# Folding the tokens of a 512-point Fourier mixer: 256 frequencies summed, 256 written as mirrors

## The chip, the cores and the metric

The kernel runs on one core of a Trainium2 chip. The metric is device time in microseconds (us) of one execution. Five engines work side by side: TensorE (PE) multiplies matrices into PSUM, VectorE (DVE) and ScalarE (ACT) read PSUM and write SBUF, GpSimd (POOL) works in SBUF, and SyncE (SP) issues most of the DMAs. Each engine takes its instructions in program order, and semaphores tie them together.

## The reference

Two layers; each has a token mixer of three branches (differential attention, grouped-query attention, Fourier mixing) and a mixture of experts (PEER). The change lies in the Fourier branch alone:

```python
FOURIER_GROUPS = 4
FOURIER_GROUP_DIM = 128
...
def fourier_mix(z):
    f = jnp.fft.fft2(z.astype(jnp.float32), axes=(1, 3), norm='ortho')
    return jnp.real(f).astype(z.dtype)
...
    d_o = diff_attention(dq, dk_att, dv_att, lam)
    g_o = gqa_attention(gq, gk_att, gv_att).reshape(b, s, GQA_WIDTH)
    f_o = fourier_mix(fz.reshape(b, s, FOURIER_GROUPS, FOURIER_GROUP_DIM)).reshape(b, s, FOURIER_WIDTH)
    branches = jnp.stack([d_o, g_o, f_o], axis=2)
    y = jnp.einsum('bsnc,ncd->bsnd', branches, lp['w_branch'])
```

There are two sequences: 128 context tokens (one tile of 128 rows) and 512 latent tokens (four tiles). Each has four groups of 128 channels, and the real part of the 2-D transform over tokens and channels is kept: Re = C_ch·(C_tok·z) − S_ch·(S_tok·z), with C and S the cosine and sine matrices.

## The kernel before, in words

Everything is unrolled by hand inside a loop over the two layers. The order on each engine is the order in which the code is written in that engine's block (`block.sync`, `block.tensor`, `block.scalar`, `block.vector`, `block.gpsimd`); no scheduler moves anything. Counting semaphores are waited for with `layer_at(l, per_layer, n)`, the n-th signal of this layer.

A layer begins with the input projections, eleven steps `project(0)` to `project(10)`, each of five token tiles. ScalarE copies each result out of PSUM and signals `z_ready`; the last two projections leave the Fourier input in `z[:, 1, tile, channel]` (tile 0 context, tiles 1 to 4 latent). VectorE adds the modulation columns that arrive between projections (`mod_add(4)`, `mod_add(5)`).

Then comes the Fourier stage, in five steps k:

- `dft_tokens(k)` on TensorE. Step 0 is the context tile, all four groups. Steps 1 to 4 are a group each of the latent tokens: the channels' tokens stand still in the array, and the 512-point cosine and sine matrices stream through, 512 columns for each of four token tiles. These two matrices (1 MB each) are slots `DFT` and `DFT + 1` of the weight stream that SyncE loads into `ring`. The results fill banks 4 and 5 and are signalled by `f1_full`.
- ScalarE copies the two banks to `acs` (`dft_out1`, signal `f1_ready`).
- `dft_channels(k)` on TensorE adds the channel transform of the cosine part and of the sine part into bank 6 or 7 (signal `f2_full`). It stands behind `dft_tokens(k + 1)`.
- ScalarE copies the result into `fT`, split over two token groups (`dft_out2`, signal `f2_ready`).

After step 4 TensorE waits for the last `f2_ready` and starts the attention with `scores(0)` and `scores(1)`. VectorE waits for the last `f2_full` (and `kv_stored`), takes `maxima(0)` and `maxima(1)` of the scores, and ScalarE takes the exponentials (`exps(0)`), for which it loads another activation table. The Fourier result `fT` itself is read only later, when the three branches are merged.

Of the kernel before, what the change touches and what calls it, by code (L numbers as in the profile page):

```python
# [35 lines left out]
P = 128  # L36
# [7 lines left out]
COLS = (3 * P, 2 * P)  # L44
# [9 lines left out]
RING = 4  # L54
SLOT = 2048
DFT = 27

# [43 lines left out]
N_F = 5  # L101
# [77 lines left out]
def trunk(nc, weights, u_rows, v_rows, consts, x_in, cond, bcol, rows, lnrows, cache_k, cache_v, x_wait,  # L179
          y, new_dk, new_dv, new_gk, new_gv, gate_matrix, gate_splits):  # L180
    ctx = ExitStack()
    with ctx:
# [89 lines left out]
        acs, _ = at("acs", [2, 2, 512], tmp_at)  # L272
# [181 lines left out]
        f2_ready = sem("f2_ready")  # L454
        lam_sum = sem("lam_sum")
# [136 lines left out]
        def _(sp):  # L592
            def load(l, n):
                sp.dma_start(slot_at(n),
                             weights[bass.ds(l * PER_LAYER + n, 1)].rearrange("o p f -> (o p) f")
                             ).then_inc(slot_full[POSITION[n]], 16)
# [193 lines left out]
        def _(pe):  # L790
# [34 lines left out]
            with pe.Fori(0, LAYERS) as l:  # L825
# [102 lines left out]
                def dft_tokens(k):  # L928
                    if k >= 1:
                        pe.wait_ge(f1_ready, layer_at(l, N_F, k))  # L930
# [5 lines left out]
                    else:  # L936
                        g = k - 1
                        for b in range(2):
                            if k == 1:
                                wait_slot(pe, l, DFT + b)  # L940
                            w = ring[:, (DFT + b) % RING, :].rearrange("p (t n) -> p t n", t=4)
                            last = group(bank(4 + b), [(z[:, 1, 1 + t, g * P:g * P + P], w[:, t, :]) for t in range(4)])
                    last.then_inc(f1_full, 1)

                def dft_channels(k):
# [3 lines left out]
                    b = 6 + k % 2  # L949
                    if k == 0:  # L950
                        pe.wait_ge(modc_ready, layer_at(l, 4, 4))
                        a = acs[:, 0, :, :].rearrange("p a (g n) -> p (a g) n", n=256)
                        rc, rs = a[:, :, 0:P], a[:, :, P:256]
                    else:
                        rc, rs = acs[:, k % 2, 0, :], acs[:, k % 2, 1, :]
                    group(bank(b), [(const[:, C_COS:C_COS + P], rc),
                                    (const[:, C_NSIN:C_NSIN + P], rs)]).then_inc(f2_full, 1)
# [6 lines left out]
                pe.wait_ge(f2_ready, layer_at(l, N_F, N_F))  # L964
# [63 lines left out]
                scores(0)  # L1028
                scores(1)
# [316 lines left out]
        def _(act):  # L1346
# [23 lines left out]
            with act.Fori(0, LAYERS) as l:  # L1370
# [96 lines left out]
                def dft_out1(k):  # L1467
                    act.wait_ge(f1_full, layer_at(l, N_F, k + 1))

                    nc.scalar.copy(acs[:, k % 2, :, :].rearrange("p a n -> p (a n)"),  # L1470
                                   PS[:, 2048:3072]).then_inc(f1_ready, 1)

                def dft_out2(k):
                    act.wait_ge(f2_full, layer_at(l, N_F, k + 1))
                    src = bank(6 + k % 2)
                    if k == 0:
                        nc.scalar.copy(fT[0][:, :, 0:P], src.rearrange("p (g n) -> p g n", g=4)).then_inc(f2_ready, 1)
                    else:
                        n = COLS[0] - P
                        nc.scalar.copy(fT[0][:, k - 1, P:P + n], src[:, 0:n])  # L1480
                        nc.scalar.copy(fT[1][:, k - 1, :], src[:, n:4 * P]).then_inc(f2_ready, 1)

                dft_out1(0)
                for k in range(1, 5):
                    dft_out1(k)
                    dft_out2(k - 1)
                dft_out2(4)
# [310 lines left out]
        def _(dve):  # L1798
# [14 lines left out]
            with dve.Fori(0, LAYERS) as l:  # L1813
# [140 lines left out]

                mod_add(4)
                mod_add(5)
                dve.wait_ge(kv_stored, 64 * (l + 1))
                dve.wait_ge(f2_full, layer_at(l, N_F, N_F))
# [525 lines left out]
def constants(np):  # L2484
# [12 lines left out]
    for layer in range(LAYERS):  # L2497
# [10 lines left out]
    dft = [(g(ang) / np.sqrt(f(4 * P))).astype(np.float32).reshape(4, P, 4 * P).transpose(1, 0, 2).reshape(P, SLOT)  # L2508
           for g in (np.cos, np.sin)]
# [3 lines left out]
def weight_stream(np, w_mod, w_in, w_branch, w_out, peer_wq, peer_subkeys, peer_u, peer_v, dft):  # L2513
# [7 lines left out]
    for l in range(LAYERS):  # L2521
# [8 lines left out]
        s[DFT], s[DFT + 1] = dft  # L2530
# [80 lines left out]
```

## Time and profile before

| | us |
|---|---|
| median of 3 runs | 4509.51 |
| lowest and highest run | 4505.32, 4511.68 |
| span of the profiled execution, first to last instruction | 4504.7 |
| PE busy in that span | 4049.5 (90%) |
| DVE, ACT, POOL busy | 3416.7, 1589.4, 1932.0 |

The time of the profiled execution is not listed apart from its span. The span lies 0.6 us below the lowest of the three runs and 4.8 us below their median, so what lies around it is at least some tenths of a microsecond. Times in the rows further down count from the start of the span. Layer 0 goes through its Fourier stage from about 269 to 309 us, layer 1 from about 2494 to 2534 us.

### The profile page before, as it was taken

How to read it: one execution, taken by the hardware profiler on the slowest of the kernel's cores; microseconds unless marked ns; L12 is line 12 of the kernel's file. 1: busy time of each engine (PE TensorE's matmuls, PEld its weight loads, DVE VectorE, ACT ScalarE, POOL GpSimd, SP SyncE). 2: the span in 40 equal slices, each digit the busy share in tenths (PEclk: the TensorE clock that was granted, in tenths of full speed). 3: DMA queues.
4: the chain of work that ended last, by engine and by line, in shares of the span. 5: the costliest groups of instructions: out<-in, count | busy, mean ns of one | idle time of the engine just before them, and what ended most of it. 6: DMA issues, size and time to landing. Idle time of an engine off the chain costs nothing.

```text
span 4504.7 us, 67455 instructions
## 1 busy us (share of the span) xinstructions
PE 4049.5 (90%) x23798; PEld 3562.2 (79%) x23798; DVE 3416.7 (76%) x6088; ACT 1589.4 (35%) x2620; POOL 1932.0 (43%) x1099
## 2 busy tenths in 40 slices
PE   5999999766899999999869999997569999999996
PEld 4967889755898888988769577897558988899885
DVE  2417246889899999999953362478989999999998
ACT  2237222256433332333232462223663333323331
POOL 1210310000688777877622003000008877688774
PEclk7999999978999999999979999998889999999998
DMA  5320665434999999999834116553469999999996
GB/s 211 148 90 1 235 226 192 171 122 163 356 403 397 395 391 378 401 394 389 329 136 157 56 62 243 201 208 138 123 203 404 402 388 395 383 385 404 390 391 245
DMA packets 345050, 1205.98 MB, mean 268 GB/s; under 512 B 27552, under 2 KB 125904, under 8 KB 278288
## 3 DMA queue, kind: packets, MB, share of 16 engines
q1 hardware_dynamic: 90224, 569.94, 32.6%
q0 software_dynamic: 151168, 552.73, 31.6%
q10 hardware_dynamic: 103456, 80.74, 5.5%
q8 instruction: 111, 1.82, 0.2%
q14 instruction: 91, 0.75, 0.1%
HBM read 1093.46 MB, written 109.84 MB: 267 GB/s over the span
## 4 chain that ended last, share of the span: by engine, by line
PE 34%; DVE 32%; POOL 9%; DVEq 9%; issue 8%; DMA 4%; ACT 3%; ACTq 0%; SPq 0%; POOLq 0%
PE PS L796 8%; PE PS L828 6%; DVE acc L2401 6%; PE PS L829 6%; PE PS L830 6%; POOL got_a L771 5%; DVE ring_lo L2371 5%; POOL got_b L771 4%; DVEq L2393 3%; DVE spare L2401 3%; DVEq L2378 3%; PE PS L800 2%; PE PS L981 2%; DMA ring<-weights 2%; DVE hT L2401 2%
## 5 line engine op out<-in xcount | busy, mean ns | idle before, releaser
L771 POOL DMA_INDIRECT got_a<-u_rows,sidx x256 | 456.7, 1784 | 1145.7 <-DMA gate_matrix<-stg 1047.9
L1666 ACT CAST ring_hi<-ring 128x2048 fp32r<-128x2048 f32 x256 | 490.0, 1915 | 1269.2 <-DMA ring<-weights 1269.2
L828 PE MATMUL PS<-hT_hi,ring_hi 128*128 128x384 f32 x2048 | 688.5, 336 | 16.1 <-ACT act_g L1754 12.7
L830 PE MATMUL PS<-hT_hi,ring_lo 128*128 128x384 f32 x2048 | 688.3, 336 | 0.0
L829 PE MATMUL PS<-hT_lo,ring_hi 128*128 128x384 f32 x2048 | 687.6, 336 | 0.0
L828 PE MATMUL PS<-ring_hi,W_hi 128*128 128x512 f32 x1536 | 607.1, 395 | 50.6 <-DVE W_lo L2387 50.5
L830 PE MATMUL PS<-ring_hi,W_lo 128*128 128x512 f32 x1536 | 604.2, 393 | 0.0
L829 PE MATMUL PS<-ring_lo,W_hi 128*128 128x512 f32 x1536 | 604.1, 393 | 0.0
L2371 DVE TENSOR_TENSOR ring_lo<-ring,ring_hi 128x2048 fp32r<-128x2048 f32 x256 | 585.8, 2288 | 19.0 <-ACT ring_hi L1666 19.0
L771 POOL DMA_INDIRECT got_b<-v_rows,sidx x256 | 429.2, 1677 | 156.1 <-DVE acc L2401 90.2
L771 POOL DMA_INDIRECT got_b<-u_rows,sidx x256 | 423.3, 1653 | 116.5 <-issue 70.7
L771 POOL DMA_INDIRECT got_a<-v_rows,sidx x256 | 390.9, 1527 | 121.6 <-issue 52.8
L828 PEld LDWEIGHTS PS<-hT_hi,ring_hi 128*128 128x128 f32 x2048 | 386.6, 189 | 22.2 <-issue 13.7
L829 PEld LDWEIGHTS PS<-hT_lo,ring_hi 128*128 128x128 f32 x2048 | 386.3, 189 | 4.8
L828 PEld LDWEIGHTS PS<-ring_hi,W_hi 128*128 128x128 f32 x1536 | 291.4, 190 | 120.6 <-DVE W_lo L2387 50.7
L830 PEld LDWEIGHTS PS<-hT_hi,ring_lo 128*128 128x128 f32 x2048 | 386.4, 189 | 0.0
L749 POOL TENSOR_TENSOR ring_lo<-ring,mhi 128x2048 fp32r<-128x2048 f32 x24 | 114.8, 4782 | 585.2 <-ACT mhi L1497 585.2
L830 PEld LDWEIGHTS PS<-ring_hi,W_lo 128*128 128x128 f32 x1536 | 291.0, 189 | 61.9
L829 PEld LDWEIGHTS PS<-ring_lo,W_hi 128*128 128x128 f32 x1536 | 291.4, 190 | 58.2
L2398 DVE SCALAR_TENSOR_TENSOR got_a<-got_a,hT 128x1024 f32<-128x1024 f32 x256 | 304.7, 1223 | 27.4 <-issue 14.9
L2398 DVE SCALAR_TENSOR_TENSOR got_b<-got_b,hT 128x1024 f32<-128x1024 f32 x256 | 302.9, 1219 | 8.4 <-DMA got_b<-u_rows,sidx 8.4
L1252 PE MATMUL PS<-ohB,ohA 128*128 128x128 f32 x1536 | 222.3, 296 | 42.9 <-ACT ohB L1698 42.7
(379 smaller groups left out, 8494.1 us busy)
## 6 DMA issues: line engine op xcount, KB each, us to landing
ring<-weights SPq DMA_DIRECT2D x420, 1024.0 KB, 7.8
G<-gate_matrix SPq DMA_DIRECT2D x128, 384.0 KB, 9.1
gate_matrix<-stg ACTq DMA_DIRECT2D x10, 4096.0 KB, 16.3
gate_splits<-mhi ACTq DMA_DIRECT2D x24, 1024.0 KB, 10.4
gate_splits<-ring_lo SPq DMA_DIRECT2D x24, 1024.0 KB, 10.0
ring_lo<-gate_splits SPq DMA_DIRECT2D x24, 1024.0 KB, 7.8
mhi<-gate_splits SPq DMA_DIRECT2D x24, 1024.0 KB, 4.8
x_wait<-x POOLq DMA_DIRECT2D x2, 2560.0 KB, 16.7
```

Source lines behind the costliest of these rows:

```text
L771: pool.indirect_dma_start(out=got[n % GB], out_offset=None, in_=u_rows[:, :] if phase % 2 == 0 else v_rows[:, :], in_offset=bass.IndirectO ...
L796: last = mm(out, a, b, start=(n == 0), stop=(n == len(pairs) - 1))
L828: mm(out, a_hi, b_hi, start=first, stop=False)
L829: mm(out, a_hi, b_lo, start=False, stop=False)
L830: return mm(out, a_lo, b_hi, start=False, stop=final)
L1252: last = mm(bank(4 + u, k * P, k * P + P), ohA[:, u, k, :], ohB[:, u, k, :], start=True, stop=True)
L1666: nc.scalar.copy(ring_hi[s][:, :], ring[:, s, :]).then_inc(hi_ready, 1)
L2371: tt(ring_lo[:, s, :], ring[:, s, :], ring_hi[s][:, :].bitcast(F32), ALU.subtract).then_inc(split_ready, 1)
L2378: dve.drain()
L2393: dve.drain()
L2398: stt(b3, b3, 1.0, hs, ALU.mult, ALU.mult, accum_out=pick16[:, c:c + 1]).then_inc(got_used, 1)
L2401: stt(sums[c % 4], b3, weight16[:, c:c + 1], sums[c % 4], ALU.mult, ALU.add).then_inc(got_used, 1)
```

## The change

For 512 tokens, cosine is even and sine odd about the half length, and adding 256 to n only changes the sign at odd frequencies. So VectorE first writes sums and differences of tokens n and n + 256 (`fold_tokens`, tile `fold`): the sums serve the even frequencies, the differences the odd ones. `dft_tokens(k)` for k of 1 to 4 then takes two token tiles in place of four, and for each parity 256 columns that hold 128 cosines and 128 sines. Of the two matrix slots only the first 512 columns are loaded (256 KB each). The result of a step is 512 wide in place of 1024, so it fits one bank, and steps take banks 4 and 5 in turn.

`dft_channels(k)` no longer adds the two parts: it writes the cosine part to the first half of bank 6 or 7 and the sine part to the second, and one more matmul of a single column puts frequency 256 in a sine column that is always zero. ScalarE copies the cosine half to `pcos`, and VectorE writes difference and sum: the frequencies below 256, and the mirrored ones, in reverse order (`frequencies`). Even and odd frequencies interleave, so each output goes to every second element. `scores(0)` is written ahead of TensorE's wait for the last `f2_ready`.

```diff
+DFT_WIDTH = 2 * 256
...
-        acs, _ = at("acs", [2, 2, 512], tmp_at)
+        acs, t = at("acs", [2, 2, 512], tmp_at)
+        fold, t = at("fold", [2, 2, 512], t)
+        pcos, t = at("pcos", [2, 256], t)
...
             def load(l, n):
-                sp.dma_start(slot_at(n),
-                             weights[bass.ds(l * PER_LAYER + n, 1)].rearrange("o p f -> (o p) f")
+                w = DFT_WIDTH if n in (DFT, DFT + 1) else SLOT
+                sp.dma_start(slot_at(n)[:, 0:w],
+                             weights[bass.ds(l * PER_LAYER + n, 1), :, 0:w].rearrange("o p f -> (o p) f")
...
                 def dft_tokens(k):
                     if k >= 1:
-                        pe.wait_ge(f1_ready, layer_at(l, N_F, k))
+                        pe.wait_ge(f1_ready, layer_at(l, N_F, max(1, k - 1)))
...
                         g = k - 1
-                        for b in range(2):
+                        if g % 2 == 0:
+                            pe.wait_ge(folded, layer_at(l, 2, g // 2 + 1))
+                        for odd in range(2):
                             if k == 1:
-                                wait_slot(pe, l, DFT + b)
-                            w = ring[:, (DFT + b) % RING, :].rearrange("p (t n) -> p t n", t=4)
-                            last = group(bank(4 + b), [(z[:, 1, 1 + t, g * P:g * P + P], w[:, t, :]) for t in range(4)])
+                                wait_slot(pe, l, DFT + odd)
+                            w = ring[:, (DFT + odd) % RING, 0:DFT_WIDTH].rearrange("p (t n) -> p t n", t=2)
+                            last = group(bank(4 + k % 2, 256 * odd, 256 * odd + 256),
+                                         [(fold[:, odd, t, g * P:g * P + P], w[:, t, :]) for t in range(2)])
...
                     if k == 0:
                         pe.wait_ge(modc_ready, layer_at(l, 4, 4))
                         a = acs[:, 0, :, :].rearrange("p a (g n) -> p (a g) n", n=256)
-                        rc, rs = a[:, :, 0:P], a[:, :, P:256]
-                    else:
-                        rc, rs = acs[:, k % 2, 0, :], acs[:, k % 2, 1, :]
-                    group(bank(b), [(const[:, C_COS:C_COS + P], rc),
-                                    (const[:, C_NSIN:C_NSIN + P], rs)]).then_inc(f2_full, 1)
+                        group(bank(b), [(c_cos, a[:, :, 0:P]),
+                                        (const[:, C_NSIN:C_NSIN + P], a[:, :, P:256])]).then_inc(f2_full, 1)
+                        return
+                    a = acs[:, k % 2, 0, :].rearrange("p (odd part n) -> p part odd n", odd=2, part=2)
+                    mm(bank(b, 0, 256), c_cos, a[:, 0, :, :], start=True, stop=True)
+                    mm(bank(b, 256, 512), c_sin, a[:, 1, :, :], start=True, stop=True)
+                    mm(bank(b, 256, 257), c_cos, a[:, 1, 0, 0:1], start=True, stop=True).then_inc(f2_full, 1)
...
                 dft_channels(4)
-                pe.wait_ge(f2_ready, layer_at(l, N_F, N_F))
...
                 scores(0)
+                pe.wait_ge(f2_ready, layer_at(l, N_F, N_F))
                 scores(1)
...
-                def dft_out2(k):
+                    if k == 0:
+                        last = nc.scalar.copy(acs[:, 0, :, :].rearrange("p a n -> p (a n)"), PS[:, 2048:3072])
+                    else:
+                        last = nc.scalar.copy(acs[:, k % 2, 0, :], bank(4 + k % 2))
+                    last.then_inc(f1_ready, 1)
+
+                def dft_cosines(k):
+
                     act.wait_ge(f2_full, layer_at(l, N_F, k + 1))
...
+                    if k >= 3:
+                        act.wait_ge(f2_ready, layer_at(l, N_F, k - 1))
+                    nc.scalar.copy(pcos[:, k % 2, :], bank(6 + k % 2, 0, 256)).then_inc(pcos_ready, 1)
...
+                def fold_tokens(n):
+
+                    cols = slice(256 * n, 256 * n + 256)
+                    dve.wait_ge(z_ready, layer_at(l, N_Z, 5 * (10 + n)))
+                    first, second = z[:, 1, 1:3, cols], z[:, 1, 3:5, cols]
+                    tt(fold[:, 0, :, cols], first, second, ALU.add)
+                    tt(fold[:, 1, :, cols], first, second, ALU.subtract).then_inc(folded, 1)
+
+                def frequencies(k):
+
+                    g, b = k - 1, 6 + k % 2
+                    dve.wait_ge(pcos_ready, layer_at(l, N_F - 1, k))
+                    c = pcos[:, k % 2, :].rearrange("p (odd n) -> p odd n", odd=2)
+                    q = bank(b, 256, 512).rearrange("p (odd n) -> p odd n", odd=2)
+                    low = fT[0][:, g, P:P + 256].rearrange("p (n odd) -> p odd n", odd=2)
+                    high = fT[1][:, g, :].rearrange("p (n odd) -> p odd n", odd=2)
+                    copy(low[:, 0, 0:1], c[:, 0, 0:1])
+                    copy(high[:, 0, 0:1], q[:, 0, 0:1])
+                    tt(low[:, 0, 1:P], c[:, 0, 1:P], q[:, 0, 1:P], ALU.subtract)
+                    tt(low[:, 1, :], c[:, 1, :], q[:, 1, :], ALU.subtract)
+                    tt(high[:, 0, P - 1:0:-1], c[:, 0, 1:P], q[:, 0, 1:P], ALU.add)
+                    tt(high[:, 1, ::-1], c[:, 1, :], q[:, 1, :], ALU.add).then_inc(f2_ready, 1)
+
                 mod_add(4)
+                fold_tokens(0)
+                fold_tokens(1)
                 mod_add(5)
+                dve.wait_ge(f2_full, layer_at(l, N_F, 1))
+                copy(fT[0][:, :, 0:P], bank(6).rearrange("p (g n) -> p g n", g=4)).then_inc(f2_ready, 1)
+                for k in range(1, 5):
+                    frequencies(k)
                 dve.wait_ge(kv_stored, 64 * (l + 1))
-                dve.wait_ge(f2_full, layer_at(l, N_F, N_F))
```

TensorE in the first steps of the stage: step 0's channels, step 2's tokens, step 1's channels (`ring` holds the matrices, `acs` the token sums, `const` the channel matrices). Each fp32 matmul listed here stands twice in the trace's counts. Before, a latent step's tokens are eight instructions of 512 columns:

```order
L796 MATMUL PS<-acs,const 128x512 [waits modc_ready,f1_ready]
L796 MATMUL PS<-acs,const 128x512
L796 MATMUL PS<-ring,z 128x512 [waits f1_ready]
L796 MATMUL PS<-ring,z 128x512 x7
L796 MATMUL PS<-acs,const 128x512 [waits f1_ready]
```

and now there are four of 256 columns, out of the folded tokens, then two of 256 columns and one of a single column for the channels:

```order
L802 MATMUL PS<-acs,const 128x512 [waits modc_ready,f1_ready]
L802 MATMUL PS<-acs,const 128x512
L802 MATMUL PS<-ring,fold 128x256 [waits f1_ready]
L802 MATMUL PS<-ring,fold 128x256 x3
L967 MATMUL PS<-acs,const 128x256 [waits f1_ready]
L968 MATMUL PS<-acs,const 128x256
L969 MATMUL PS<-acs,const 128x1
```

What moved: the step went from ten rows of 512 columns to six of 256 and one of 1; the context step keeps its two of 512.

ScalarE through the whole stage, before (`prob` is the first exponential of the attention):

```order
L1470 COPY acs<-PS 128x1024 [waits f1_full]
L1480 COPY fT_a<-PS 128x256 [waits f2_full]
L1481 COPY fT_b<-PS 128x256
L1480 COPY fT_a<-PS 128x256 [waits f2_full]
L1481 COPY fT_b<-PS 128x256
L1506 ISA
L1509 ACT_TABLE_LOAD
L1509 ACTIVATE prob,rsum<-PS,nbias 128x128 [waits mx_ready]
```

and now:

```order
L1484 COPY acs<-PS 128x512 [waits f1_full]
L1492 COPY pcos<-PS 128x256 [waits f2_full]
L1484 COPY acs<-PS 128x512 [waits f1_full]
L1492 COPY pcos<-PS 128x256 [waits f2_ready,f2_full] x2
L1518 ISA
L1521 ACT_TABLE_LOAD
L1521 ACTIVATE prob,rsum<-PS,nbias 128x128 [waits mx_ready]
```

The copies shrank to half and the second copy of a step is gone; the table load still stands right behind the last copy.

VectorE at the end of the stage, before (`nbias` is written by `maxima`):

```order
L1922 TENSOR_REDUCE modc<-PS 128x16 [waits col_full]
L1924 TENSOR_TENSOR modc<-modc,bc 128x16
L1957 REGISTER_ALU
L1969 ISA [waits f2_full,kv_stored]
L1972 TENSOR_REDUCE nbias<-PS 128x2 [waits s_full]
```

and now, from the last call of `frequencies` on:

```order
L1983 COPY fT_a<-pcos 128x1 [waits pcos_ready]
L1984 COPY fT_b<-PS 128x1
L1985 TENSOR_TENSOR fT_a<-pcos,PS 128x127
L1986 TENSOR_TENSOR fT_a<-pcos,PS 128x128
L1987 TENSOR_TENSOR fT_b<-pcos,PS 128x127
L1988 TENSOR_TENSOR fT_b<-pcos,PS 128x128
L1998 REGISTER_ALU
L2009 ISA [waits kv_stored]
L2012 TENSOR_REDUCE nbias<-PS 128x2 [waits s_full]
```

Ahead of `maxima(0)` there now stand four such groups of six instructions, where there was only a wait.

## Rows read from the trace of the kernel before

**Rows 1.** The profile's page, part 1: busy us, share of the span, instructions.

```profile
PE 4049.5 (90%) x23798; PEld 3562.2 (79%) x23798; DVE 3416.7 (76%) x6088; ACT 1589.4 (35%) x2620; POOL 1932.0 (43%) x1099
```

**Rows 2.** Busy time in stretches of layer 0; PEclk is TensorE's granted clock.

```profile
core 0: us, PE busy (x) PEld busy (x) DVE busy (x) ACT busy (x) POOL busy (x), PEclk, DMA share, GB/s
272.00:290.00 18.00, 18.00 (x42) 8.02 (x43) 0.00 (x0) 3.21 (x5) 0.00 (x0) 1.00 0.02 10
...
318.00:324.00 6.00, 5.88 (x25) 3.54 (x25) 3.24 (x12) 3.29 (x16) 0.00 (x0) 0.50 0.01 1
...
330.00:400.00 70.00, 65.65 (x516) 48.17 (x517) 50.83 (x87) 49.81 (x123) 4.51 (x1) 0.98 0.04 16
```

**Rows 3.** TensorE in order of time, both layers: start, us, what, [idle before].

```profile
268.00 1.03 PE L800 MATMUL PS<-const,mrow 128*128 128x128 f32 x8
268.87 1.89 PE L934 MATMUL PS<-const,z 128*128 128x256 f32 x8
271.94 7.13 PE L796 MATMUL PS<-ring,z 128*128 128x512 f32 x16 [1.18 <-ACT acs L1470]
278.90 1.88 PE L796 MATMUL PS<-acs,const 128*128 128x512 f32 x4
280.62 7.03 PE L796 MATMUL PS<-ring,z 128*128 128x512 f32 x16
...
308.99 0.71 PE L981 MATMUL PS<-kT,qT_a 64*128 64x128 f32 x8 [0.74 <-ACT fT_b L1481]
...
2496.77 7.13 PE L796 MATMUL PS<-ring,z 128*128 128x512 f32 x16 [1.18 <-ACT acs L1470]
```

**Rows 4.** The chain of work that ended last, layer 0: start, us, what.

```profile
271.94 36.33 PE PS L796 x84
...
308.56 0.38 ACT fT_b L1481
308.95 1.28 ACT L1509
```

**Rows 5.** ScalarE in order of time: copies, and each layer's first exponential.

```profile
248.00 0.59 ACT L1448 COPY kT<-PS 128x512 f32<-128x512 f32 x1 [2.25 <-PE PS L800]
...
268.19 0.37 ACT L1432 COPY z<-PS 128x256 f32<-128x256 f32 x1 [2.51 <-PE PS L830]
...
310.25 0.37 ACT L1509 ACTIVATE prob<-PS,nbias 128x128 f32<-128x128 f32 x1
...
2535.08 0.37 ACT L1509 ACTIVATE prob<-PS,nbias 128x128 f32<-128x128 f32 x1
```

**Rows 6.** VectorE in order of time, layer 0.

```profile
269.07 0.23 DVE L1922 TENSOR_REDUCE modc<-PS 128x16 f32<-128x64 f32 x1 [37.52 <-PE PS L800]
...
309.53 0.76 DVE L1972 TENSOR_REDUCE nbias<-PS 128x2 f32<-128x256 f32 x2 [39.99 <-PE PS L981]
...
313.63 0.35 DVE L1998 TENSOR_SCALAR oall<-PS,rinv 128x128 f32<-128x128 f32 x1 [0.34 <-PE PS L796]
313.90 0.15 DVE L1979 RECIPROCAL rinv<-rsum 128x2 f32<-128x2 f32 x1
```

**Rows 7.** VectorE, groups by line and shape, first 560 us: busy, mean ns.

```profile
L2049 DVE TENSOR_TENSOR mT_a<-PS,sg 128x384 f32<-128x384 f32 x8 | 4.5, 558 | 30.7 <-ACT sg L1561 30.7
...
L1912 DVE TENSOR_TENSOR z<-rot 128x1024 f32<-128x1024 f32 x3 | 3.7, 1226 | 0.2
...
L1910 DVE TENSOR_TENSOR rot<-z,const 128x1024 f32<-128x1024 f32 x3 | 3.7, 1218 | 0.0
...
L1867 DVE TENSOR_TENSOR lamp<-row 128x128 f32<-128x128 f32 x1 | 0.3, 276 | 0.0
...
L1872 DVE COPY lamw<-const 128x1 f32 x1 | 0.2, 153 | 0.0
```

**Rows 8.** GpSimd, its last work ahead of the stage, layer 0.

```profile
249.70 0.54 POOL L743 DMA_DIRECT2D new_gv<-V  x1
```

**Rows 9.** Waits of SP's DMA queue, first 520 us: total, times, longest.

```profile
SPq L594 <- PE PS L1024: 151.2, 1, 151.2
```

More of the change, by code:

```diff
@@ L454, in trunk @@
         f2_ready = sem("f2_ready")
+        folded = sem("folded")
+        pcos_ready = sem("pcos_ready")
         lam_sum = sem("lam_sum")
@@ L949, in dft_channels @@
                     b = 6 + k % 2
+                    c_cos, c_sin = const[:, C_COS:C_COS + P], const[:, C_SIN:C_SIN + P]
                     if k == 0:
@@ L1468, in dft_out1 @@
                     act.wait_ge(f1_full, layer_at(l, N_F, k + 1))
-                    nc.scalar.copy(acs[:, k % 2, :, :].rearrange("p a n -> p (a n)"),
-                                   PS[:, 2048:3072]).then_inc(f1_ready, 1)
-                def dft_out2(k):
-                    act.wait_ge(f2_full, layer_at(l, N_F, k + 1))
[L1475 to L1481, printed above, removed]
+                    if k == 0:
[4 more added lines that the diff above has]
+                def dft_cosines(k):
+                    act.wait_ge(f2_full, layer_at(l, N_F, k + 1))
+                    if k >= 3:
+                        act.wait_ge(f2_ready, layer_at(l, N_F, k - 1))
+                    nc.scalar.copy(pcos[:, k % 2, :], bank(6 + k % 2, 0, 256)).then_inc(pcos_ready, 1)
                 dft_out1(0)
-                for k in range(1, 5):
+                dft_out1(1)
+                for k in range(2, 5):
                     dft_out1(k)
-                    dft_out2(k - 1)
-                dft_out2(4)
+                    dft_cosines(k - 1)
+                dft_cosines(4)
                 def slot_hi(group, g):
@@ L2507, in constants @@
     ang = 2 * np.pi * ((m[:, None] * m[None, :]) % (4 * P)) / (4 * P)
-    dft = [(g(ang) / np.sqrt(f(4 * P))).astype(np.float32).reshape(4, P, 4 * P).transpose(1, 0, 2).reshape(P, SLOT)
-           for g in (np.cos, np.sin)]
+    c512, s512 = np.cos(ang) / np.sqrt(f(4 * P)), np.sin(ang) / np.sqrt(f(4 * P))
+    even, odd = 2 * np.arange(P), 2 * np.arange(P) + 1
+    even_sin = s512[:, even]
+    even_sin[:, 0] = c512[:, 2 * P]
+    dft = [np.concatenate([a, b], 1)[:2 * P].astype(np.float32).reshape(2, P, 2 * P).transpose(1, 0, 2).reshape(P, DFT_WIDTH)
+           for a, b in ((c512[:, even], even_sin), (c512[:, odd], s512[:, odd]))]
     return table, dft
@@ L2529, in weight_stream @@
             s[IN_SLOT[k]] = columns(w_in[l], c0)
-        s[DFT], s[DFT + 1] = dft
+        s[DFT, :, 0:DFT_WIDTH], s[DFT + 1, :, 0:DFT_WIDTH] = dft
         for group in range(2):
```

## Prediction

> **What bounds the kernel now.** I read the page first, then stretches, then TensorE in order of time, then the chain. TensorE is busy 90% of the span and VectorE 76% [rows 1], but these are means over the whole kernel; the change touches one stage. In that stage TensorE has no gap at all, 18.00 of 18.00 us at the full granted clock (2.4 GHz), while VectorE does nothing (0.00 us), ScalarE 3.21 us and the DMA share is 0.02 [rows 2]. The chain says the same: one piece of 36.33 us of TensorE, from 271.94 us on, then ScalarE's last copy and its table load, 1.28 us at 308.95 [rows 4]. So the stage is as long as its matmuls. It begins for this count at T = 271.94 us, when step 1's first matmul is released by ScalarE's copy (TensorE had waited 1.18 us), and ends when the first exponential of the attention starts, at 310.25 us [rows 3, 5]: 38.31 us. Layer 1 has the same: 2496.77 to 2535.08 us [rows 3, 5], again 38.31 us. I follow every engine from T to that exponential, because scores, maxima and exponentials are the first things that need it over.
>
> **What TensorE is freed of.** A recorded fp32 matmul of 512 columns takes the array 0.43 us: 16 in 7.13 us, and the next group starts 6.96 us after the first [rows 3]. One of 256 columns takes 0.214 us: eight in 1.89 us, of which the last's lag is some 0.2 [rows 3]. Per latent step the tokens were 16 × 0.43 = 6.86 us and the channels 4 × 0.43 = 1.72 us (278.90 to 280.62, rows 3). Now the tokens are 8 × 0.214 = 1.71 us (four listed, eight recorded) and the channels 4 × 0.214 + 2 of one column. The trace has no one-column matmul at the full clock. Nothing is the lower bound; the upper is a 128-column one, 0.11 us (eight in 1.03 us, rows 3), whose array weights are loaded as often. I take the upper, since the weights still have to come: 1.08 us in all. The context step's channels stay at 1.72 us. TensorE now runs, in us after T: tokens 1 from 0, channels 0 from 1.71, tokens 2 from 3.43, channels 1 from 5.14, tokens 3 from 6.22, channels 2 from 7.93, tokens 4 from 9.01, channels 3 from 10.72, channels 4 from 11.80 to 12.88, in place of 36.33.
>
> **Does anything hold it in between?** ScalarE copies 512 columns in 0.59 us and 256 in 0.37 [rows 5], against a step of 2.79 us of TensorE. The tightest wait is channels 4, which needs the copy of tokens 4: tokens end at 10.72 and their results some 0.2 later, plus 0.59 is 11.5, 0.3 before 11.80. The others have 2 us or more. ScalarE's order puts the next step's copy ahead of the cosines, and both are short, so nothing queues there.
>
> **What VectorE gets.** Folding: a two-input operation takes 558 ns for 384 elements and 1226 for 1024 [rows 7], so about 0.69 us for 512, and there are four. The first pair can run once projection 9 is copied, some 15 us before T, while VectorE idles (37.52 us of it before 269.07, rows 6). The second waits for the copy at 268.19 + 0.37 us [rows 5] and ends near 269.95; step 3 needs it at T + 6.2. `mod_add(5)` stands behind it and slips from 269.07 to 270.0, ending near 270.4; channels 0 wait for that, at 273.65. So the folding costs nothing, with 3 us to spare.
>
> `frequencies(k)` is two copies of one element and four sums of 127 or 128, one input in PSUM. A PSUM read of 128 is followed 0.27 us later by the next instruction (313.63 to 313.90, rows 6), a one-element copy takes 0.15 [rows 7]: 4 × 0.27 + 2 × 0.15 = 1.4 us a group. Lower bound 1.0: four at 0.2 (276 ns alone, rows 7, overlapped) and two at 0.1. Upper bound 2.5: the sums at twice the price, because every output goes to every second element and two of them run backwards. Writing every second element has a row: 1226 ns against 1218 for the plain form [rows 7], no difference. Backwards has none.
>
> The Trainium skill (VectorE: DVE Perf Modes, section on the TRN2 errata) speaks against such small pieces: a fixed latency is paid once per instruction, and it advises 512 elements or more. By its formula for PSUM sources a group is an estimate of 4 × 248 + 2 × 121 cycles at 0.96 GHz, 1.3 us, which would give 4463.5 us for the kernel. The row's 0.27 us agrees with it.
>
> **The tail.** Channels 4 end at 12.9; ScalarE's cosines follow to 13.4, then its table load of 1.28 us [rows 4] to 14.6. VectorE has group 3 from 12.3 (channels 3 end 11.80, cosines 0.37, handing over 0.1) to 13.7 and group 4 to 15.1. `scores(0)` runs meanwhile; `maxima(0)` takes 0.42 (two in 0.76, rows 6), so the first exponential starts at T + 15.5. Behind VectorE's last group wait `scores(1)` and all maxima, and that is counted here: of the tail, 2.2 us are VectorE's. `maxima(1)` comes 0.7 later, as long as the first exponentials take, as before. The `kv_stored` wait still stands ahead: its DMAs are issued by 250.2 [rows 8], 37 us before.
>
> **The rest.** The two matrix loads shrink to a quarter. They were not waited for: what released TensorE at T was ScalarE [rows 3]. If they had been late, the gain would be larger. The loads behind them go on earlier, and then SP waits 151.2 us for the end of the attention [rows 9]: the merge's loads hang on work, not on a clock, so they move with it. GpSimd is idle until the attention.
>
> **Sum.** 38.3 − 15.5 = 22.8 us per layer, 45.6 for two. The profiled span is 4504.7; its own time is not listed, and the nearest, the lowest run, is 0.6 above. From the median of 4509.5, 4.8 above the span, 4463.9, say **4464 us**, 1.0% less. With groups of 1.0 us the exponential starts at 14.9, gaining 46.9 (4462.6); with 2.5, group 4 ends at 17.3, the exponential starts at 17.8, gaining 41.1 (4468.4). Adding 5 us for the spread of runs and for where low-clock stretches fall, the likeliest case is 4456 to 4473.
>
> **Rivals.**
>
> *The clock falls inside the shortened stage.* Now the clock is 1.00 there and 0.50 (1.2 GHz) at 318 to 324 us, where TensorE does small work between waits [rows 2]. The stage after has one gap of 1.2 us before it, as before, and then 12.9 us without one; against this rival. If it fell all the same, 12.9 us would become 25.8, the gain 9.9 per layer, and the time 4490; for half the stage, 4477. The Trainium skill (TensorE: Matmul & The Clock Gate, Part 1) says that idleness brings the half clock back. The trace agrees as far as the attention's first units go. Chance 8%.
>
> *VectorE becomes the bound.* It does when a group exceeds TensorE's step of 2.79 us. At 4 us a group, from T + 6.7, the last ends at 22.7, the exponential starts at 23.2, and the time is 4479. For it: backwards writing is unseen. Against it: rows of every other kind. Chance 5%.
>
> *Slower: the backward sums are far worse.* Same place, other end. With two of the six instructions backwards, the gain is gone when 6.7 + 4F + 0.5 reaches 38.3, F = 7.8 us, that is 3.4 us for one backward sum of 128, twelve times the forward one. At 5 us each F is 10.9, the exponential starts at 50.8 and the time is 4534. Nothing in the rows comes near. Chance 2%.
>
> *It doesn't shorten the kernel.* If something with its own due time waited behind the stage, the 22.8 us would turn into idle time: 4509. I found no such thing: VectorE's wait of 39.99 us ended with the scores [rows 6], TensorE's and ScalarE's are in the chain, and SP's comes later. Chance 3%.
>
> **How the numbers follow.** Forecast 82%, clock 8, VectorE 5, no gain 3, slower 2. About 0.2% (9 us) is what a measurement of this kernel can tell from no change. Faster: 82 + 8 + 5 = 95%; same 3%; slower 2%. The range reaches from 4455 to 4478, the near half of the two middle rivals.
>
> **What would show it.** Right: PS<-ring,fold as eight records in 1.9 us, steps of about 2.8 us, the clock at 1.00, the first exponential 15 to 16 us after step 1's start, VectorE's groups at 1.4 us, and the rest of the kernel shifted by 22.8 and 45.6 us. Wrong: a gap on TensorE between steps ended by VectorE, a group over 2 us, a clock of 0.50 before the scores, or a stretch after the attention that has grown by what this one lost.

## The result, and the profile after

The changed kernel took 4451.54 us (median of 4 runs, 4446.56 to 4455.21); the kernel before took 4507.41 us beside it (4 runs, 4505.27 to 4511.68). The ratio is 0.9878, 95% interval 0.9866 to 0.9890: 50 to 60 us less, where 45.6 were predicted. The time lies 3.5 us below the predicted range. The profiled execution took 4454.33 us, 1.8 more than its span.

The page's part 1, which answers to [rows 1]; then the stage and the attention's first units in stretches, for [rows 2]:

```profile
PE 4001.1 (90%) x23750; PEld 3550.2 (80%) x23750; DVE 3433.9 (77%) x6146; ACT 1581.5 (36%) x2610; POOL 1907.6 (43%) x1099
```

```profile
core 0: us, PE busy (x) PEld busy (x) DVE busy (x) ACT busy (x) POOL busy (x), PEclk, DMA share, GB/s
271.80:284.90 13.10, 13.10 (x62) 10.89 (x62) 3.32 (x18) 3.46 (x7) 0.00 (x0) 1.00 0.09 23
284.90:288.00 3.10, 1.34 (x13) 0.86 (x12) 2.48 (x12) 2.92 (x9) 0.00 (x0) 1.00 0.71 296
288.00:302.00 14.00, 13.40 (x58) 7.79 (x56) 8.64 (x32) 7.08 (x36) 0.00 (x0) 0.51 0.00 1
```

TensorE lost 48 us of work and VectorE gained 17; both shares stayed within a point. In the stage TensorE still has no gap, at 1.00 of its clock. Right behind it TensorE was busy 1.34 of 3.10 us, still at 1.00; the low clock (0.51, nearly all of it at 1.2 GHz) comes only after that, with the attention's small first units, as in [rows 2].

The stage in order of time, all engines (start, us, engine and line, what, [idle before]); the last row is layer 1's step 1, for [rows 3, 5, 6]:

```profile
268.37 0.69 DVE L1972 TENSOR_TENSOR fold<-z 128x512 f32<-128x512 f32 x1 [14.62 <-ACT z L1444]
...
270.56 1.01 ACT L1482 COPY acs<-PS 128x1024 f32<-128x1024 f32 x1 [2.23 <-PE PS L940]
...
271.80 1.99 PE L802 MATMUL PS<-ring,fold 128*128 128x256 f32 x8 [1.27 <-ACT acs L1482]
...
273.63 1.88 PE L802 MATMUL PS<-acs,const 128*128 128x512 f32 x4
...
277.07 0.59 PE L967 MATMUL PS<-acs,const 128*128 128x256 f32 x2
...
277.93 0.28 PE L969 MATMUL PS<-acs,const 128*128 128x1 f32 x2
...
278.07 1.97 PE L802 MATMUL PS<-ring,fold 128*128 128x256 f32 x8
...
280.89 1.97 PE L802 MATMUL PS<-ring,fold 128*128 128x256 f32 x8
...
284.85 0.49 PE L992 MATMUL PS<-kT,qT_a 64*128 64x128 f32 x4
284.96 0.37 ACT L1492 COPY pcos<-PS 128x256 f32<-128x256 f32 x1 [0.71 <-PE PS L969]
...
285.35 1.28 ACT L1521 ACT_TABLE_LOAD   x1
285.37 0.15 DVE L1983 COPY fT_a<-pcos 128x1 f32<-128x1 f32 x1
...
285.69 0.28 DVE L1986 TENSOR_TENSOR fT_a<-pcos,PS 128x128 f32<-128x128 f32 x1
285.89 0.28 DVE L1987 TENSOR_TENSOR fT_b<-pcos,PS 128x127 f32<-128x127 f32 x1
286.09 0.28 DVE L1988 TENSOR_TENSOR fT_b<-pcos,PS 128x128 f32<-128x128 f32 x1
286.29 0.42 DVE L2012 TENSOR_REDUCE nbias<-PS 128x2 f32<-128x256 f32 x1
...
286.74 0.37 ACT L1521 ACTIVATE prob<-PS,nbias 128x128 f32<-128x128 f32 x1
...
2467.94 1.99 PE L802 MATMUL PS<-ring,fold 128*128 128x256 f32 x8 [1.27 <-ACT acs L1482]
...
2482.87 0.37 ACT L1521 ACTIVATE prob<-PS,nbias 128x128 f32<-128x128 f32 x1
```

T is 271.80 and the first exponential 286.74: 14.94 us in place of 38.31; layer 1 the same (2467.94 to 2482.87). The stage gave 2 × 23.4 = 46.7 us, 1.1 more than predicted. The spans differ by 4504.7 − 4452.5 = 52.2 us, so some 5 us came from elsewhere in this pair, and 9 by the medians.

Where? I divided each profile at ScalarE's copy of step 0, the first exponential, the end of the last one-hot matmul (`PS<-ohB,ohA`, after which the expert stage begins) and the end of its last matmul. The first piece is the stage: 310.25 − 270.80 = 39.45 us before, 286.74 − 270.56 = 16.18 after. Layer 0's expert stage took 1107.1 us before and 1101.4 after, layer 1's 1106.7 and 1105.1. So in this pair the rest of the gain lay in the expert stages, layer 0's above all.

In the expert stage SyncE loads weights, 1 MB a piece (`ring`), and gates (`G`, from the `gate_matrix` that ScalarE has stored); GpSimd gathers rows (`got_a`, `got_b`) for VectorE; and ScalarE and VectorE write the high and the low half of the weighted activations, `W_hi` and `W_lo`, for TensorE. I divided every profile in this way; the experiments are about the stage (e7, e8, e11, e12, e15) and about that rest.

### The profile page after: what moved, and what is told of

It is laid out like the page before. It is cut to its first block, busy times and chain, and to the rows that moved or that the text cites. A ratio compares the mean times of both kernels' runs of the same rounds, so it can differ in the third digit from the quotient of the medians.

```text
span 4452.5 us, 67421 instructions
## 1 busy us (share of the span) xinstructions
PE 4001.1 (90%) x23750; PEld 3550.2 (80%) x23750; DVE 3433.9 (77%) x6146; ACT 1581.5 (36%) x2610; POOL 1907.6 (43%) x1099
## 4 chain that ended last, share of the span: by engine, by line
PE 40%; DVE 31%; DVEq 9%; issue 7%; POOL 5%; DMA 4%; ACT 3%; ACTq 0%; SPq 0%; POOLq 0%
PE PS L834 8%; PE PS L835 8%; PE PS L836 8%; PE PS L802 7%; DVE acc L2441 6%; DVE ring_lo L2411 5%; DVEq L2433 3%; DMA ring<-weights 3%; POOL got_a L777 3%; DVE spare L2441 3%; DVEq L2418 3%; PE PS L806 2%; POOL got_b L777 2%; PE PS L992 2%; DVE W_lo L2427 2%
## 5 line engine op out<-in xcount | busy, mean ns | idle before, releaser
L777 POOL DMA_INDIRECT got_a<-u_rows,sidx x256 | 425.4, 1662 | 1144.4 <-DMA gate_matrix<-stg 1048.6
## 6 DMA issues: line engine op xcount, KB each, us to landing
gate_splits<-mhi ACTq DMA_DIRECT2D x24, 1024.0 KB, 10.2
gate_splits<-ring_lo SPq DMA_DIRECT2D x24, 1024.0 KB, 10.2
```

The costliest lines, as they stand in the source:

```text
L777: pool.indirect_dma_start(out=got[n % GB], out_offset=None, in_=u_rows[:, :] if phase % 2 == 0 else v_rows[:, :], in_offset=bass.IndirectO ...
```

## Experiments

Differences are means of a kernel's runs less the mean of the kernel before on the same occasion (4 runs on the first occasion, 15 to 21 on the later ones). One standard error of such a difference is 1.5 to 3.7 us with four runs and 1.0 to 1.7 with ten or eleven.

**Both kernels once more, a padded stage, full loads.**

> The changed kernel once more, on another occasion and with more runs. Theory S (the gain is the stage alone, 2 x 23.4 = 46.7 us; the other 5 to 9 us were spread of a few runs): 44 to 50 us below the kernel before, near 4461. Theory X (something outside the stage also became shorter, always): 53 to 59 us below it again, near 4452.

> The kernel before once more, for a second profile of it. No change of its time (ratio 1.000 within 0.1%). Theory S: the first 45 us of layer 0's expert stage, 1147 to 1190 us in the first profile, differ between the two profiles of the same kernel by 5 us or so. Theory X: they are the same within 1 us.

```diff
 # e3: the changed kernel, dft_tokens
+                            for _ in range((5, 4, 4, 5)[g]):
                                 last = group(bank(4 + k % 2, 256 * odd, 256 * odd + 256), ...
 # e4: the changed kernel, load
-                w = DFT_WIDTH if n in (DFT, DFT + 1) else SLOT
+                w = SLOT
```

> The changed kernel with the token matmuls of steps 1 to 4 repeated 5, 4, 4 and 5 times, so that TensorE's part of the stage is 36.8 us in place of 12.9 (before: 36.3) and the first exponential starts at T + 38.8 (before: 38.3). The result is unchanged. Theory S: as long as the kernel before, +1 us, within 3 us. Theory X with a cause that doesn't hang on the stage's length (the smaller matrix loads, instructions placed otherwise): 6 to 10 us faster than the kernel before.

> The changed kernel with the two matrix slots loaded in full again, 1 MB each in place of 256 KB; the matmuls read the first 512 columns only. Theory S, and the prediction's statement that nobody waits for these loads: same time as the changed kernel, within 2 us. Theory X with the loads as its cause: 5 to 9 us slower than the changed kernel, near 4460.

Measured: e1 4455.38 us (52.3 less than before), e2 +1.9, e3 +0.7, e4 −52.7. The loads are not it: nobody waits for the matrices, whole or quartered. Some of the extra came back in e1, whose 52.3 us lie between the bands of theory S (44 to 50) and theory X (53 to 59), and it was gone when the stage was padded. The second profile of the kernel before started layer 0's expert stage as badly as the first: the 32nd matmul of `W_hi` came 69.4 and 72.2 us after the last one-hot matmul (2.8 us apart, between the two theories again), 65.3 and 65.7 in the two profiles of the changed kernel. In layer 1 all of these profiles lay between 65.2 and 67.3. From this came theory R.

**A stage of middle length; ScalarE held; bank 7; groups done twice.**

```diff
 # e5: the changed kernel, dft_tokens
+                            for _ in range(3):
                                 last = group(...
 # e6: the kernel before, behind the last gate_matrix store
+                    if final:
+                        for _ in range(10):
+                            nc.scalar.copy(used, const[:, 0:1])
+                            act.drain()
 # e7: the changed kernel (ScalarE's copy of step 1 reads bank 7 likewise)
-                        pe.wait_ge(f1_ready, layer_at(l, N_F, max(1, k - 1)))
+                    if k == 1:
+                        pe.wait_ge(modc_ready, layer_at(l, 4, 4))
+                    if k == 2:
+                        pe.wait_ge(f1_ready, layer_at(l, N_F, 1))
...
-                            last = group(bank(4 + k % 2, 256 * odd, 256 * odd + 256),
+                            last = group(bank(7 if k == 1 else 4 + k % 2, 256 * odd, 256 * odd + 256),
 # e8: the six instructions of frequencies(k) stand twice, dve.drain() between
```

> The changed kernel with the token matmuls of steps 1 to 4 done three times each, so that TensorE's part of the stage is 26.6 us and the first exponential starts at T + 28.7, 9.6 us less than in the kernel before. The result is unchanged. Theory S (the stage alone, plus spread): 19 us below the kernel before, within 3 us. Theory R (a shorter stage also changes how the race at the start of layer 0's expert stage ends, which gives another 5 us): 23 to 26 us below if the race ends as in the changed kernel, 17 to 21 if as in the kernel before; the profile tells which, by the time from the last one-hot matmul to the 32nd matmul of W_hi in layer 0 (65 us or 70).

> The kernel before, with ten tiny ScalarE copies (each with a drain, 3 us or so in all) put behind the issue of the last gate-matrix store at the start of the expert stage of each layer. Theory R (in layer 0 of the kernel before ScalarE comes out of that issue too early, so SyncE's second 1 MB weight load is issued ahead of the gathers that VectorE needs next): that load is issued 3 us later, the gathers land earlier, and the kernel gets 3 to 6 us faster in spite of the added work. Theory S: no change, or 1 to 6 us slower.

> The changed kernel with step 1's tokens in PSUM bank 7 in place of 5, so that TensorE need not wait for ScalarE's copy of the context step (the 1.27 us gap before T); it waits for the modulation columns instead, which are there 0.6 us before the context tokens end. The stage, from the context tokens on, gets 1.2 us shorter in each layer: the first exponential starts near 285.5 us in layer 0 (286.74 in the changed kernel), and the kernel takes 2.4 us less than the changed kernel, which is below what the times can tell but not below what the profile can.

> The changed kernel with VectorE's six instructions of a frequency group done twice (a drain between), about 2.0 us a group in place of 0.95. The result is unchanged. The groups lie beside TensorE's steps of 2.8 us except for the last one and a half: the last group ends 1.9 us later, and the first exponential starts near 288.7 us in layer 0 (286.74). The kernel takes 4 us more than the changed kernel. If VectorE were hidden to the end: no change of that start. If VectorE were the bound of every step: 4 us later or more.

e5 took 18.8 us less than before, just its stage (2 × 9.46 = 18.9), and its layer 0 start was slow, 68.8; so was layer 1's, 69.9, though nothing was held there. e6 did in layer 0 what theory R says: SyncE's second load came at 27.7 us (23.6 and 24.5 in the two profiles of the kernel before), the 32nd matmul at 65.9. But layer 1 was held as well and went to 69.1, and the kernel took 2.4 us more, not 3 to 6 less.

e7, TensorE and ScalarE in order of time:

```profile
268.80 1.89 PE L944 MATMUL PS<-const,z 128*128 128x256 f32 x8
270.53 1.90 PE L802 MATMUL PS<-ring,fold 128*128 128x256 f32 x8
...
285.38 0.37 ACT L1525 ACTIVATE prob<-PS,nbias 128x128 f32<-128x128 f32 x1
```

The gap before T is gone: the stage from ScalarE's first copy is 14.65 us, 1.53 less per layer (1.2 expected). Its median, 4450.84, can't be told from those of the changed kernel (4451.54 to 4460.59).

In e8 the stage took 18.15 us, 1.97 more per layer than in the changed kernel, as expected; VectorE's last group and a half lie on the path, the other groups beside TensorE.

**SyncE's second load held back; scores first alone; forward sums.**

```diff
 # e9 (the kernel before) and e10 (e7): SyncE, first round of the expert loop only
                             sp.wait_ge(h_full, ...)
+                            sp.wait_ge(got_used, layer_at(l, N_GATHER, 6))
 # e11: the kernel before
-                pe.wait_ge(f2_ready, layer_at(l, N_F, N_F))
                 scores(0)
+                pe.wait_ge(f2_ready, layer_at(l, N_F, N_F))
 # e12: the changed kernel, frequencies
-                    tt(high[:, 0, P - 1:0:-1], c[:, 0, 1:P], q[:, 0, 1:P], ALU.add)
-                    tt(high[:, 1, ::-1], c[:, 1, :], q[:, 1, :], ALU.add)
+                    tt(high[:, 0, 1:P], c[:, 0, 1:P], q[:, 0, 1:P], ALU.add)
+                    tt(high[:, 1, :], c[:, 1, :], q[:, 1, :], ALU.add)
```

> The kernel before; SyncE issues the second 1 MB weight load of each layer's expert stage only once VectorE has used the sixth gather (some 27.5 us after the last one-hot matmul); nothing else waits. Theory R: in layer 0 the 32nd matmul of W_hi comes 65 to 67 us after the last one-hot matmul (69.4 and 72.2 in the two profiles of the kernel before), in layer 1 66 to 67 as before, and the kernel is 3 to 5 us faster. Theory S (the start of the expert stage is noise): no change.

> The changed kernel with step 1's tokens in bank 7 and with SyncE's second load behind the sixth gather. Theory R: 65 to 67 us to the 32nd matmul of W_hi in both layers, 3 us under the changed kernel from the bank and 0 to 2 from the load: 57 to 60 us below the kernel before. Theory S: the bank's 3 us alone, near 50 below the kernel before.

> The kernel before with one part of the change alone: scores(0) ahead of TensorE's wait for the last copy into fT. TensorE starts scores(0) 0.7 us earlier (308.3 in place of 308.99 in layer 0), but the first exponential waits for ScalarE's table load, which ended at 310.23 and is not moved: it starts at 310.2, as before, and the time is that of the kernel before within 1 us. If the scores set the start: 0.7 us earlier per layer, 1.4 us in all.

> The changed kernel with VectorE's two sums of each group written forwards in place of backwards (the mirrored frequencies then stand in the wrong order). If a backward write costs nothing, as the equal 0.28 us in the profile says: a group takes 0.92 to 1.0 us again, the first exponential starts near 286.7 us in layer 0. If it cost something: the group shorter by twice that cost, and the start up to 0.4 us earlier.

e9 speaks against the cause that theory R named. The second load did come at 27.8 us, the 32nd matmul of layer 0 still at 69.1, and the time was the same (−0.9). e10 took 53.5 us less than before: the stage of e7 and no gain from the load.

e11 took +1.0, no difference. Its rows:

```profile
311.32 0.49 PE L980 MATMUL PS<-kT,qT_a 64*128 64x128 f32 x4
...
311.86 0.42 DVE L1972 TENSOR_REDUCE nbias<-PS 128x2 f32<-128x256 f32 x1 [39.18 <-PE PS L980]
312.09 1.28 ACT L1509 ACT_TABLE_LOAD   x1
...
313.39 0.37 ACT L1509 ACTIVATE prob<-PS,nbias 128x128 f32<-128x128 f32 x1
```

The maximum is there at 312.28, but the exponential waits until the table load ends at 313.37. Alone, this part of the change is worth nothing; e11's stage is 39.45 us, as before.

e12, VectorE's last group, with lines 1987 and 1988 forwards:

```profile
286.77 0.28 DVE L1985 TENSOR_TENSOR fT_a<-pcos,PS 128x127 f32<-128x127 f32 x1
...
287.36 0.28 DVE L1988 TENSOR_TENSOR fT_b<-pcos,PS 128x128 f32<-128x128 f32 x1
```

0.28 us each, as backwards; the fourth starts 0.59 us after the first, so they start 0.20 us apart as in the changed kernel; and a stage of 16.18 us again (this profile had reached it 1.3 us later). Its layer 0 start was slow (69.8), though the stage was short. e12 leaves the mirrored order out and ran once (4453.98 us), so its time is not used.

**Other texts, long and short stages.**

```diff
 # e13: the first padded kernel with other repeats; e14: e7 padded with (5, 4, 4, 5)
-                            for _ in range((5, 4, 4, 5)[g]):
+                            for _ in range((5, 5, 4, 4)[g]):
 # e15: the changed kernel
-                scores(0)
                 pe.wait_ge(f2_ready, layer_at(l, N_F, N_F))
+                scores(0)
 # e16: the changed kernel, no edit
```

> The changed kernel padded as in the first padded kernel, but with the repeats as 5, 5, 4 and 4: the same length of TensorE's part (36.8 us), another program text. By the stage: +1 to +2 us against the kernel before. Theory L (what lies beyond the stage hangs on how early the expert stage of layer 0 is reached): 0 to +2 us, as the first padded kernel. Theory N (it hangs on the program's text, whatever the length): anything from -6 to +2.

> The bank-7 kernel padded with 5, 4, 4 and 5 repeats: by the stage 1.3 us less than the kernel before. Theory L: 0 to 3 us less. Theory N: 4 to 8 us less, as the unpadded bank-7 kernel is 4 us below its own stage sum.

> The changed kernel with one part undone: scores(0) behind TensorE's wait for the last frequencies again. scores(0) then starts when VectorE's last group ends, at 286.3 us in place of 284.85 in layer 0, and the first exponential 1.3 us later than in the changed kernel (288.0 in place of 286.7). By the stage 44 us below the kernel before; theories L and N both 47 to 51 us below.

> The changed kernel a third time, on the chip of the padded kernels. By the stage 46.5 us below the kernel before; theory L: 50 to 55 below, as in both calls so far.

e13 took 2.5 us less than before, where its stage is 1.8 more; e14 4.7 less by the means and 1.7 by the medians (stage: 1.3 less). By the means that is outside theory L and inside theory N, but by less than two standard errors, and by the medians e14 is inside theory L. e15 took 55.5 us less, more than the 47 to 51 of both theories. Its stage was 0.68 us longer than in the changed kernel, not 1.3; VectorE's last sum, then the scores, the maximum and the exponential:

```profile
285.80 1.28 ACT L1521 ACT_TABLE_LOAD   x1
...
286.54 0.28 DVE L1988 TENSOR_TENSOR fT_b<-pcos,PS 128x128 f32<-128x128 f32 x1
286.88 0.71 PE L992 MATMUL PS<-kT,qT_a 64*128 64x128 f32 x8 [1.50 <-DVE fT_b L1988]
287.42 0.76 DVE L2012 TENSOR_REDUCE nbias<-PS 128x2 f32<-128x256 f32 x2 [0.59 <-PE PS L992]
287.88 0.37 ACT L1521 ACTIVATE prob<-PS,nbias 128x128 f32<-128x128 f32 x1 [0.79 <-DVE nbias L2012]
```

The maximum starts 0.88 us after VectorE's last sum (286.54 to 287.42), and 0.20 in the changed kernel (286.09 to 286.29), where the scores were there before: that is the 0.68 us. The table load is not on the path here: it is over at 287.08. e16 took 52.3 us less than before on the mean, 49.2 by the medians (4460.59 us, runs from 4448.08 to 4464.32). That is inside theory L's 50 to 55 by the means and just outside by the medians. Its profile had a slow start in layer 0, 70.1: one program, both outcomes.

All of it in one table: the stage's part is both layers' difference to 39.45 us, "rest" the measured difference less that, "start" the time from the last one-hot matmul to the 32nd matmul of `W_hi` in layer 0.

| kernel | stage, us | stage's part | measured | rest | start |
|---|---|---|---|---|---|
| changed, 1st occasion | 16.18 | −46.5 | −56.7 | −10.2 | 65.3 |
| e1 changed | 16.18 | −46.5 | −52.3 | −5.7 | 65.7 |
| e16 changed | 16.18 | −46.5 | −52.3 | −5.8 | 70.1 |
| e4 full loads | 16.18 | −46.5 | −52.7 | −6.2 | 65.4 |
| e15 scores late | 16.86 | −45.2 | −55.5 | −10.3 | 65.5 |
| e8 groups twice | 18.15 | −42.6 | −45.3 | −2.7 | 66.0 |
| e7 bank 7 | 14.65 | −49.6 | −53.0 | −3.4 | 67.6 |
| e10 bank 7, load held | 14.65 | −49.6 | −53.5 | −3.9 | 66.8 |
| e5 three times | 29.99 | −18.9 | −18.8 | +0.1 | 68.8 |
| e14 bank 7 padded | 38.82 | −1.3 | −4.7 | −3.4 | 70.3 |
| e3 padded | 40.35 | +1.8 | +0.7 | −1.1 | 69.9 |
| e13 padded b | 40.35 | +1.8 | −2.5 | −4.3 | 70.4 |
| e2 before | 39.45 | 0 | +1.9 | +1.9 | 72.2 |
| e6 before, held | 39.45 | 0 | +2.4 | +2.4 | 65.9 |
| e9 before, load held | 39.45 | 0 | −0.9 | −0.9 | 69.1 |
| e11 scores first | 39.45 | 0 | +1.0 | +1.0 | 72.2 |

The stage's part explains the short, middle and long kernels as groups, to within some 10 us; it does not explain the order inside a group. The rest is −6.0 on the mean of the eight short ones, −2.9 on that of the three long ones with the change's text, +0.1 in e5, which has that text too, and +1.1 on the mean of the four with the text of before. e2 is the kernel before itself and has +1.9, so the −2.9 is not far outside the noise.

What a slow start looks like: the 32nd matmul of `W_hi` in layer 0, first of the profile after (the last one-hot matmul ended at 1117.72), then of e16, the same program (1120.53):

```profile
1183.00 0.39 PE L834 MATMUL PS<-ring_hi,W_hi 128*128 128x512 f32 x1
```

```profile
1190.62 0.39 PE L834 MATMUL PS<-ring_hi,W_hi 128*128 128x512 f32 x1
```

Waits of TensorE and VectorE in layer 0's expert start (total us, times, longest), of the same two:

```profile
PE PS L834 <- DVE W_lo L2427: 0.5, 1, 0.5
...
DVE got_b L2438 <- DMA got_b<-u_rows,sidx: 0.4, 1, 0.4
```

```profile
PE PS L834 <- DVE W_lo L2427: 4.4, 1, 4.4
...
DVE got_b L2438 <- DMA got_b<-u_rows,sidx: 5.1, 3, 2.2
```

VectorE waits for gathered rows (`got_b`), the low half of the weights (`W_lo`) stands behind them on VectorE, and TensorE waits for that. Gathers, 1 MB weight loads and the gate matrix's store share the DMA engines there (20.75 MB in 59 us of the profile after, 352 GB/s on the mean). With a short stage the start was fast in seven profiles of nine (65.3 to 67.6; slow in e12 and e16); with a long or middle one it was slow in eight profiles of nine (68.8 to 72.2; the ninth is e6, where ScalarE was held). Seven ninths of the 4 to 5 us between the outcomes is about 3.5 us, the size of the difference between −6.0 and −2.9. That the start makes the time is argued from this, not shown: over all 18 profiles layer 0's expert stage took 1105.6 us on the mean of the eight profiles with a start of up to 67.6 us (1101.4 to 1108.8) and 1108.5 on that of the ten with 68.8 us or more (1103.8 to 1111.7), and the two overlap.

One thing goes with the start that theory R had in part. ScalarE's first cast of the stage (`ring_hi`) stands behind its three issues of the gate matrix's store, which hold it. In layer 0 it began 6.9 to 9.9 us after the last one-hot matmul in those ten profiles, and 10.2 to 11.2 in six of those eight (9.2 in e7 and e8). e6 moved it, to 10.6, and started in 65.9 us; e9 moved the load alone and left it at 6.9. No run moved it in the changed kernel, and in layer 1 of e5 it came at 10.4 with a start of 69.9, so this is a lead and not a cause shown. Why a shorter stage makes the fast outcome likelier stays open, and so does the −2.9.

## Why the prediction was wrong, step by step

**The step that failed** is the end of the sum: that the rest of the kernel is shifted by 22.8 and 45.6 us and keeps its length, with 5 us put around it for the spread. The rest got 3 to 10 us shorter in the eight kernels with a short stage, in layer 0's expert stage above all (1109.4 us on the mean of the five profiles with the text of before, 1105.5 on that of the nine with a short stage), and the kernel's own runs spread over 16 us (4448.08 to 4464.32 in e16). What made it shorter stays open. Of the 12.4 us between the sum's 4463.9 and the measured 4451.54, the rest of the kernel is 9.2, the stage 1.1, and 2.1 are the starting point: the sum began at 4509.5, and the kernel before had a median of 4507.41 beside the result.

The trace of before could not have shown it as a whole, since its two expert stages took 1107.1 and 1106.7 us; the start of the stage differed (69.4 us to the 32nd matmul in layer 0, 67.3 in layer 1, with the same code), but I read that trace only up to the Fourier stage's end. The runs on record said more: three of them spread over 6.4 us. By its own terms the lower end is 4462.6 − 5 = 4457.6; the prediction wrote 4456 and then 4455 and gave no term for the difference. (Another slip changes nothing: one backward sum at F = 7.8 us comes to 3.5 us, not 3.4.)

How far below the range the time fell is in part chance. The medians on the later occasions, 4455.38 and 4460.59 us, lie inside the predicted range, the first at its edge; but the gains, 55.9, 52.7 and 49.2 us by the medians, are all above the predicted 45.6.

**The stage itself came out.** Its 23.4 us per layer stand against 22.8:

- TensorE: tokens 1.73 to 1.83 us from start to start (1.71 predicted), a step 280.89 − 278.07 = 2.82 (2.79), no gap, full clock. The one-column matmuls took 0.07 us each (two between 277.93 and 278.07), between the bounds of nothing and 0.11.
- ScalarE and the folding: right. The folds took 0.69 us each and cost nothing.
- VectorE's group was the mis-sized term: 286.29 − 285.37 = 0.92 us, below the lower bound of 1.0; I took 1.4. The 0.27 us of [rows 6] is not the pace of these sums: they start 0.20 us apart, though each is listed as 0.28. The Trainium skill (VectorE: DVE Perf Modes, section on the TRN2 errata), which I used for an estimate of 1.3 us, is too dear here: its 248 cycles at 0.96 GHz are 0.26 us, near the 0.28 that one sum is listed with, but the trace has the next one start after 0.20. With a group of 1.0 the prediction itself gave 14.9 us for the start of the exponential, which is what was measured.
- The tail: predicted as VectorE's last group, then the maximum; right, by e8 and e15. The table load ends only 0.08 us before the maximum (286.63 against 286.71), so a faster group alone would have gained no more than that.

**The rivals.** The clock did not fall inside the stage. (The row of [rows 2] at 0.50 shows no waiting by itself, TensorE is busy 5.88 of 6.00 us in it; in the profile after the waiting lies ahead of the low clock, 1.34 us busy of 3.10.) VectorE did not become the bound of a step: 0.92 of 2.8 us; e8 doubles it and only the tail grows. Backward sums cost nothing (e12). And SP's wait for the end of the attention stayed, so the merge's loads moved along:

```profile
SPq L600 <- PE PS L1035: 149.8, 1, 149.8
```

## What to carry to other kernels

A gain on the path adds up as matmuls removed, less the new tail: that worked to 3%. The length of a later stage in which engines wait for DMAs is not a constant, however: before a shift is passed through at par, profile the same program twice, and give the range what that stage differs by (layer 0's expert stage: 1107.1 and 1110.9 us before, 1101.4 to 1109.0 in three profiles of the changed kernel). Two layers of one trace may not tell: here they were 0.4 us apart. And time one part alone where two could hide each other: the reordered scores were worth nothing by themselves (e11), since the table load ended later, and 0.68 us a layer once the rest of the change stood (e15).

## What was not expected of the hardware

GpSimd's issue of the second of the gathers around the start of the expert stage took 5.38 to 5.41 us in all five profiles with the text of before, in both layers, and 3.18 to 3.20 in the thirteen with the change's, though nobody edited it. GpSimd and VectorE at that place, before, then after:

```profile
1137.59 5.39 POOL L771 DMA_INDIRECT got_a<-u_rows,sidx  x1 [0.30 <-issue]
1143.28 0.94 POOL L771 DMA_INDIRECT got_a<-u_rows,sidx  x1 [0.30 <-issue]
...
1136.59 3.35 DVE L2366 TENSOR_TENSOR hT_lo<-hT,hT_hi 128x3072 fp32r<-128x3072 f32 x1
1139.86 2.28 DVE L2371 TENSOR_TENSOR ring_lo<-ring,ring_hi 128x2048 fp32r<-128x2048 f32 x1
```

```profile
1114.77 3.19 POOL L777 DMA_INDIRECT got_a<-u_rows,sidx  x1 [0.30 <-issue]
1118.26 1.88 POOL L777 DMA_INDIRECT got_a<-u_rows,sidx  x1 [0.30 <-issue]
...
1113.77 3.35 DVE L2406 TENSOR_TENSOR hT_lo<-hT,hT_hi 128x3072 fp32r<-128x3072 f32 x1
1117.04 2.28 DVE L2411 TENSOR_TENSOR ring_lo<-ring,ring_hi 128x2048 fp32r<-128x2048 f32 x1
```

Before, the gather ends at 1142.98, 0.84 us after VectorE's second operation (1142.14); after, at 1117.96, 0.84 us after the first (1117.12). The third gather takes 0.94 us once both operations are over, and 1.88 where it starts inside the second; then it ends 0.82 us after that one (1120.14 and 1119.32). So it looks as if a gather slips into the seam between the two operations or misses it. The Trainium skill (GPSIMD Engine Reference, section 1, Specifications) says that GpSimd's SBUF access contends with VectorE instructions that have two SBUF inputs, as both of these have; the rows agree. Why the seam is met in one program and missed in the other, no run shows. It lets the third gather start 2.2 us earlier, counted from the last one-hot matmul, in every kernel with the change, long stage or short, but end only 1.3 us earlier. It could be a part of the −2.9 that the long ones keep; that was not tried, and e5, which has it too, kept nothing.
